# A two-layer hybrid decoder step: state-space outputs written in step order, three state products moved ahead of the last tables, the gate's first products placed among the last steps, heads and angle tables reordered

### What is the reference?

```python
# layer 0: 16 query heads in 4 groups, window 128, one learned sink per head
scores = einsum(q, k) * HEAD_DIM**-0.5          # masked to the window
probs  = softmax(concat([scores, sink]))[..., :-1]
x = x + einsum(probs, v) @ w_o
x = x + conv_ffn(rmsnorm(x))
# layer 1: 64 channel groups of 16, one complex state of 64 per group
h  = rmsnorm(x)
bu = einsum(h, bb)                               # into the states
x_t = ab * x_(t-1) + bu_t                        # complex recurrence over the 512 tokens
y  = real(einsum(x_t, c)) + d_skip * h
z  = gelu(y) @ w_glu                             # 1024 -> 2048
x  = x + z[:, :1024] * sigmoid(z[:, 1024:])
x  = x + conv_ffn(rmsnorm(x))
```

### What does the change do?

Five things are changed.

1. **Decode scores.** POOL copies the decode queries into `q_pair`, with zeros in the rows of the other head, so 16 matmuls of 128 rows by 8 columns replace 32 of 64 by 4; the first 8 stand in the last qkv unit, the others behind `query_stat(7)`. The decode values become 16 matmuls of 128 by 128 weights in place of 32 of 128 by 64. The sinks of the decode rows come in 8 transfers in place of 16.
2. **Attention order.** TensorE: the first half of the next scores goes ahead of `reciprocals(j)`, which now follows `turn(2j+1)`. ACT: `recips_out(j)` follows the second head's copy. DVE: `weights(j)` goes ahead of `attn_out(j-1)`. The first six of the eight input tiles of wo's unit 0 are multiplied ahead of `pv(6)` and `pv(7)` (three each), and its last tile behind the first three of unit 1 (`two_units`).
3. **Angle tables.** The six doublings are cut into 17 pieces of at most 128 elements a row and interleaved with the output tables (`E_CHUNKS`).
4. **State-space order.** `states_in(1)` goes ahead of the last R and T, `table_outputs(0)` (the Toeplitz half of `outputs`) ahead of the second turn of the responses, and S of parts 1, 3, 5, 7 uses banks 0-1, of parts 2, 4, 6 banks 2-3. BOTH goes from 6 to 5, so that ACT copies both halves of the sixth turned table. Both decays are made early. Six of the eight input tiles of glu's unit 0 stand ahead of the last three `turn_outputs`.
5. **z in step order.** z is written with the 64 chunks of one step next to each other. The residual update of x (L1522) reads and writes x with a stride of 8 words in exchange, in two instructions for one.

```diff
-        BOTH = 6
+        BOTH = 5
+        E_CHUNKS = (((0, 0, 1), (1, 0, 1)), ((2, 0, 1), (3, 0, 1)), ((3, 1, 2), (4, 0, 1)), ((4, 1, 4),),
+                    ((5, 0, 2),), ((5, 2, 4),), ((5, 4, 6),), ((5, 6, 8),))
+        def v_bank(j):
+            return 2 if j and j % 2 == 0 else 0
...
+            def pair_queries(p):
+                if p == 0:
+                    pool.wait_ge(sem("ks_turned"), 2)
+                    after(pool.memset(q_pair[:], 0.0))
+                pool.wait_ge(sem("q_rstd"), p + 1)
+                pool.wait_ge(evac, 2 + (8, 12)[p])
+                for e in range(2):
+                    ...
+                    ins.then_inc(sem("q_paired"), 1)
...
+            def double_angles(lev, c):
+                n = 1 << lev
+                m = min(GP, P // n)
+                q = slice(c * m, (c + 1) * m)
+                ...
             for j in range(NJ):
                 ...
                 pool.dma_start(c_scr[j], t[:]).then_inc(sem(f"c_out{j % 2}"), 16)
+                for lev, first, last in E_CHUNKS[j]:
+                    for c in range(first, last):
+                        double_angles(lev, c)
-            for lev in range(6):
-                ...
...
                 attn_turn(2 * j, ...)
                 if j == 0:
                     sample_scores()
-                recips_out(j)
                 if j + 1 < NPR:
                     attn_exp(2 * j + 2)
                 attn_turn(2 * j + 1)
+                recips_out(j)
...
-                    stt(tiles(x, it), glu_out[:], 0.5, tiles(x, it), ALU.mult, ALU.add)
+                    stt(xs, glu_out[:, 0:SEQ].rearrange("p (s c) -> p s c", s=CH), 0.5, xs, ALU.mult, ALU.add)
+                    stt(xd, glu_out[:, SEQ:TOK], 0.5, xd, ALU.mult, ALU.add)
...
+            def two_units(name, hi, lo, k0, ready, lead):
+                unit_part(name, 0, 0, hi, lo, k0, KT - 1, ready)
+                unit_part(name, 0, 1, hi, lo, 0, lead, ready)
+                unit_part(name, 0, 0, hi, lo, KT - 1, KT, ready)
+                unit_part(name, 0, 1, hi, lo, lead, KT, ready)
+                rest(name, hi, lo)
...
             for j in range(NPR):
                 if j:
                     turn(2 * j)
-                reciprocals(j)
                 if j + 2 < NPR:
                     scores(j + 2, 0)
                 turn(2 * j + 1)
+                reciprocals(j)
                 if j + 2 < NPR:
                     scores(j + 2, 1)
+                if j == NPR - 2:
+                    unit_part("wo", 0, 0, op_hi, op_lo, 0, 3, (op_ready, 0))
+                elif j == NPR - 1:
+                    unit_part("wo", 0, 0, op_hi, op_lo, 3, 6, (op_ready, 0))
                 pv(j)
-            stage("wo", op_hi, op_lo, (op_ready, 0))
+            two_units("wo", op_hi, op_lo, 6, (op_ready, 0), 3)
...
                 if j == 4:
                     turn_responses(0)
-                if j == BOTH - 1:
                     states_in(0)
-            states_in(1)
+                if j == 6:
+                    states_in(1)
+            table_outputs(0)
             turn_responses(1)
+            states_in(2)
+            state_outputs(0)
```

More of the change, by code:

```diff
@@ L204, in trunk_program @@
         rsb = [sq[1], sqs]
-        skip_d = [place(f"skip_d{h}", GROUPS * GC // 2, at=(REC, CC + 2048)[h])[0] for h in range(2)]
+        skip_d = [place(f"skip_d{h}", GROUPS * GC // 2, at=(REC, MASKS)[h])[0] for h in range(2)]
         vrot = [place(f"vrot{b}", JQ * NC, at=REC + 1024 * b)[0] for b in range(2)]
@@ L210, in trunk_program @@
         resp_t = rstd[:, 0:512]
-        decay = [sq[0][:, 0:JQ * NC], rstd[:, 0:JQ * NC]]
+        decay = [sq[0][:, b * JQ * NC:(b + 1) * JQ * NC] for b in range(2)]
         zst = [place(f"zst{b}", 2 * JQ * NC, at=CC + 2048 * b)[0] for b in range(2)]
@@ L1473, in _ @@
                 b = j % 2
[L1474 removed]
+                v = [ps[:, v_bank(j) + ri, 0:288].rearrange("p (q c) -> p q c", q=JQ) for ri in range(2)]
                 e = [t[:].rearrange("p (q c) -> p q c", q=JQ) for t in rots[j % ROTS]]
@@ L1568, in norm_stat, with rest @@
                 ins.then_inc(stat_done, 1)
+            def rest(name, hi, lo):
+                with pe.Fori(1, INFO[name][3] // 2) as n:
+                    for b in range(2):
+                        unit(name, n, b, hi, lo)
+            def two_units(name, hi, lo, k0, ready, lead):
[4 more added lines that the diff above has]
+                rest(name, hi, lo)
             def stage(name, hi, lo, ready):
@@ L1577, in stage @@
                 unit(name, 0, 1, hi, lo)
-                with pe.Fori(1, INFO[name][3] // 2) as n:
-                    for b in range(2):
-                        unit(name, n, b, hi, lo)
+                rest(name, hi, lo)
             pe.sem_inc(units_done, 2)
@@ L1669, in keys_turn, with sample_scores, sample_stat @@
                 ins.then_inc(sem("ks_turned"), 1)
+            def sample_scores(p):
+                pe.wait_ge(sem("q_paired"), 2 * p + 2)
+                pe.wait_ge(sem("ksT_new"), 1)
+                pe.wait_ge(sem("ksT_done"), 2)
+                for n in range(NS):
+                    c0 = n * HEADS + 8 * p
+                    ins = pe.matmul(ps[:, 6, 256 + c0:256 + c0 + 8], ksT[:, (2 * n + p) * P:(2 * n + p + 1) * P],
+                                    q_pair[:, c0:c0 + 8], start=True, stop=True)
+                ins.then_inc(sem("s_scored"), 1)
+            def sample_stat():
+                pe.wait_ge(sem("qn_sq_done"), 1)
+                pe.matmul(ps[:, 6, 16:17], qn_sq[:], ones[:, 0:1], start=True, stop=True).then_inc(sem("qn_stat"), 1)
             for u in range(12):
```

194 lines of the change are left out of this document (96 added, 98 removed).

### What does the profiler show before the change?

One profiled execution on the slowest core, in us unless ns is written; L12 is line 12 of the kernel. 1 busy time (PEld: TensorE's weight loads), 2 busy tenths in 40 slices (PEclk: granted clock), 3 DMA queues, 4 the chain that ended last, 5 costly groups with the idle time before them and its releaser, 6 DMA issues. The chain is left out here.

```text
span 1167.7 us, 25260 instructions
## 1 busy us (share of the span) xinstructions
PE 1116.0 (96%) x9826; PEld 1092.5 (94%) x9826; DVE 725.3 (62%) x1132; ACT 458.3 (39%) x752; POOL 397.2 (34%) x624
## 2 busy tenths in 40 slices
PE   5999879999999999799998889999999999999998
PEld 5998669999999999799997779999999999999998
DVE  5874745688875258877436944457777433777632
ACT  5424773454442134344344333335444312444310
POOL 7013007999998879700337840000000000000000
PEclk9998999999999999899999999999999999999999
DMA  8322002333353332423756523222223322222322
GB/s 260 127 73 65 2 1 75 132 119 126 128 190 136 122 122 77 144 90 110 271 154 192 135 86 99 90 90 72 92 95 102 112 69 90 90 90 90 117 86 100
DMA packets 47959, 129.05 MB, mean 111 GB/s; under 512 B 12320, under 2 KB 17680, under 8 KB 47904
## 3 DMA queue, kind: packets, MB, share of 16 engines
q1 hardware_dynamic: 42272, 114.68, 30.1%
q0 software_dynamic: 5632, 13.63, 3.7%
HBM read 109.79 MB, written 18.21 MB: 110 GB/s over the span
## 5 line engine op out<-in xcount | busy, mean ns | idle before, releaser
L1547 PE MATMUL ps<-hx_hi,w_hi 128*128 128x260 f32 x1600 | 457.4, 286 | 22.5 <-DVE w_lo L1032 18.4
L1549 PE MATMUL ps<-hx_hi,w_lo 128*128 128x260 f32 x1600 | 454.4, 284 | 0.0
L1548 PE MATMUL ps<-hx_lo,w_hi 128*128 128x260 f32 x1600 | 453.2, 283 | 0.0
L722 ACT ACTIVATE w_hi<-w_raw 128x1024 fp32r<-128x1024 f32 (+1 forms) x156 | 175.6, 1126 | 445.7 <-PE ps L1549 441.4
L1547 PEld LDWEIGHTS ps<-hx_hi,w_hi 128*128 128x128 f32 x1600 | 303.7, 190 | 25.9 <-DVE w_lo L1032 11.9
L1549 PEld LDWEIGHTS ps<-hx_hi,w_lo 128*128 128x128 f32 x1600 | 303.6, 190 | 0.0
L1548 PEld LDWEIGHTS ps<-hx_lo,w_hi 128*128 128x128 f32 x1600 | 303.5, 190 | 0.1
L1032 DVE TENSOR_TENSOR w_lo<-w_raw,w_hi 128x1024 fp32r<-128x1024 f32 (+1 forms) x156 | 208.6, 1337 | 98.1 <-ACT w_hi L722 97.9
L1547 PE MATMUL ps<-hid_hi,w_hi 128*128 128x260 f32 x704 | 199.1, 283 | 0.5 <-DVE hid_lo L1372 0.5
L1548 PE MATMUL ps<-hid_lo,w_hi 128*128 128x260 f32 x704 | 198.7, 282 | 0.0
L1549 PE MATMUL ps<-hid_hi,w_lo 128*128 128x260 f32 x704 | 198.7, 282 | 0.0
(11 more groups left out here) (284 smaller groups left out, 1576.3 us busy)
## 6 DMA issues: line engine op xcount, KB each, us to landing
w_raw<-in_wup SPq DMA_DIRECT2D x88, 512.0 KB, 3.3
w_raw<-in_wdn SPq DMA_DIRECT2D x32, 704.0 KB, 4.1
w_raw<-in_wglu SPq DMA_DIRECT2D x16, 512.0 KB, 3.4
w_raw<-in_wqkv SPq DMA_DIRECT2D x12, 512.0 KB, 3.4
w_raw<-in_wo SPq DMA_DIRECT2D x8, 512.0 KB, 3.3
g_scr<-rec POOLq DMA_DIRECT2D x8, 512.0 KB, 3.1
c_scr<-rec POOLq DMA_DIRECT2D x8, 512.0 KB, 3.3
wst<-g_scr SPq DMA_DIRECT2D x8, 512.0 KB, 7.7
```

The lines of the kernel that those rows point to most:

```text
L722: act.activation(w_hi[b][:, 0:kt * P], w_raw[b][:, 0:kt * P], ACT.Copy).then_inc(hi_done, 1)
L1547: pe.matmul(out, wh, xh, start=(k == 0), stop=False)
L1548: pe.matmul(out, wh, xl, start=False, stop=False)
L1549: ins = pe.matmul(out, wl, xh, start=False, stop=(k == kt - 1))
```

### What were the times without the change?

| | |
|---|---|
| Time, median of 3 runs | 1167.6 us (1167.45 to 1169.94) |
| Profiled execution | 1169.49 us, span 1167.7 us |
| TensorE busy | 1116.0 us (96%) |
| DVE busy | 725.3 us (62%) |
| ACT busy | 458.3 us (39%) |
| POOL busy | 397.2 us (34%) |
| DMA moved | 129.05 MB |

### Faster or slower?

Change in run time: -1.8%.

Four executions of the changed kernel took 1144.48 to 1153.15 us, median 1146.8; four of the kernel before beside them 1167.45 to 1169.94, median 1168.7. The ratio is 0.9821, 95% interval 0.9804 to 0.9838: 21.9 us faster. The forecast was 1140 in a range of 1131 to 1150. The median lies in that range and 7 us above the forecast, outside the narrower 1136 to 1144 that the forecast itself was given. 1.1 of the 7 us is the base: the forecast started from 1167.6, and the kernel before took 1168.7 here. The experiments had to find the rest.

What follows compares the result with a forecast made beforehand. It took TensorE, busy nearly everywhere, as the bound. Attention 14.0, angle tables 8.8 and state-space layer 5.5, less 0.5 at the gate, made 27.8 us faster: 1140 us, range 1131 to 1150, own range 1136 to 1144.

Steps and rivals of the forecast that it cites:

- Attention start: Decode scores and first response: 1.9 us less score work, 0.75 us idle removed, perhaps half clock avoided; 4.5 us gained.
- rival 3: Clock stays up entering attention and layer 1, and the Toeplitz table lands earlier: 1136 us; chance 0.1.
- Pairs 1 to 5: Attention pairs: period 7.82 to 6.7 us gains 5.6; decode weights cost 1.2, decode values 1.3; net 3.1 us.
- Attention end: Last two attention pairs up to the first wo matmul: wo matmuls fill TensorE's waits; 7.0 us gained.
- Angle tables: Up stage, 466 to 490 us: short POOL pieces remove TensorE's stall and its half clock; 8.8 us gained.
- Layer 1 and gate: State-space layer gains 5.5 us from entry, steps and tail; the gate's last strided x update loses 0.5.
- Toeplitz wait: State-space entry: TensorE waits 2.7 us for the table's transfer, leaving 0.4 us gained at DVE's fifth part.
- The steps: State-space steps: less DVE work cuts the period from 6.03 to 5.5 us; three full steps gain 1.6.
- number 2: Attention stays in a ring at 7.5 us a pair, half clock at 107 stays: 1146 us; chance 0.12.
- number 1: Toeplitz table wait at layer 1's entry, with low clock, cancels the layer's gain: 1145.5 us; chance 0.12.
- Number 4: Up stage: angle pieces spread the stall through DVE-POOL locking, 4 to 5 us stay: 1144.5 us; chance 0.08.
- number 5: Pieces make POOL late with the angle table, so layer 1 starts late: slower, up to 1181 us; chance 0.03.

Runs made afterwards that it cites:

- second profile: The changed kernel, unaltered, profiled again in a later run: 1143.77 us; that run's median was 1148.84 us, ratio 0.9831 to the kernel before.
- first profile: The profiled execution of the changed kernel's first four, the slowest of them: 1153.15 us, span 1151.4.
- narrow-values run: Changed kernel with decode values back as 64 instructions with 64-wide stationary sides: 1145.94 us, ratio 0.9805 to the kernel before.
- three runs: The changed kernel, unaltered, measured three times against the kernel before: medians 1146.8, 1148.84 and 1146.17 us, ratios 0.9821, 0.9831 and 0.9821.
- run of the angle table alone: Kernel before with only the angle table cut into 17 pieces between the output tables: 1158.73 us, ratio 0.9914.
- run with the late Toeplitz half: Changed kernel with part 0's Toeplitz half back behind the second turn of responses and states in of part 2: 1148.0 us, ratio 0.9812.
- last version: Changed kernel with all-column decode scores (moved) and values, late Toeplitz half, z in token order, decode-weight turn one head later: 1140.67 us, ratio 0.9759.
- first version with all columns: Changed kernel with decode products streaming all remaining columns instead of 8, first eight score products moved beside the others: 1143.17 us, ratio 0.9779.

### Why was the prediction right, and where it was off?

Against the profile of before, the second profile of the changed kernel (clock 0.998) gains 25.7 us in the span, the first (0.989) 16.3. Term by term, the second profile first:

- **Attention start**, from `query_stat(6)` to the end of the first value product: 18.6 us before, 14.6 and 19.4 after. Forecast 4.5 faster; 4.0 faster and 0.8 slower. This is the step that was mis-sized most. 5.17 us for the scores was a duration taken across a fall of the clock. I subtracted from it a full-clock estimate and called 1.9 us a saving of work; at one clock the work is the same. The 1.9 was clock, and 4.5 leaned towards the case in which the clock stays up. That case is rare. Fifteen executions of the changed kernel have 4.6 to 27.6 us at 1.2 GHz, median 13.8, so 6.9 us lost, where I had counted about 1 at the start and 1.6 at layer 1. With the product of 1138.6 and the 1.8 us around the span, the kernel would take 1140.4 with no 1.2 GHz at all. So the forecast is the time of a clock that stays up, and rival 3, which named that case, got a tenth and 1136.
- **Pairs 1 to 5**: from the first value product's end to the sixth's, 41.5 before, 40.0 in the second profile: 1.4, not 3.1. Five periods of 7.82 was too much for before: without the decode work its five pairs average 7.67. Now the waits of 0.41 to 1.01 for ACT keep them at 6.97 in place of 6.7, so five pairs gain 3.5 and not 5.6. The decode values took 3.74, 0.117 an instruction, not 3.3 (0.4 more). In return the wait for the decode weights cost 0.4 more than before and not 1.2, because the old order had not hidden it, as this line of before shows: 0.85 us of waiting. ACT's decode copy of 0.27 stands behind the first head's copy and makes three of the 0.41 waits.

```profile
136.93 0.30 PE L1713 MATMUL ps<-ident,s_pr 128*128 128x128 f32 x1 [0.85 <-DVE s_pr L1314]
```

- **Attention end**: 16.1 before; 13.8, less 4.3 of wo, after: 6.6 faster, forecast 7.0.
- **Angle tables**: 9.8 us between the first gap of up00 and the waiting response of layer 1 (388.9 to 379.1), forecast 8.8. POOL was 26 us later with the table than worked out in the first profile and 18 in the second. The pieces are not why: the 90 of 128 elements took 0.62 us in the mean, as counted. POOL began its tables at 180.24 and 172.54, where 14 us earlier than before would have been 165.3, so 15 and 7 us of it are there. The rest I did not separate. It stayed hidden.
- **Layer 1 and gate**: 162.6 to 157.8, 4.8 faster, forecast 5.0. The sum is right by luck, for its terms are not. The fifth scans end 2.1 us earlier behind the waiting response (35.84 before, 33.70 now), where 0.4 was forecast: the Toeplitz wait was priced as if DVE stood behind it. The steps gained 0.07 a period (6.03 to 5.96), not 0.5. The tail and the gate gave 2.5 in place of 3.0. In the steps, the kernel before stood at two limits within 0.1 us of each other: DVE's own instructions, 6.03, and the ring through POOL. I had looked at DVE's 6.03, TensorE's 5.45 and POOL's 5.35 each by itself. But POOL's six operations, 4.75, start when the scans end, and the next scans end 1.13 after the last of the six. Shortening DVE's work only let the scans start early and stretch. Now "never idle" is true of DVE and misleading: the scans wait inside their own duration.

The terms sum to 26.6. The start of the kernel was 1.0 us later in this profile (1.16 in the first; not in the narrow-values run, 101.03 against 101.05; I don't know why), which leaves about the 25.7. The median of the fifteen executions has 9.2 us more at 1.2 GHz than this one, 4.6 us lost, and that makes 21: inside the 20.0 to 22.4 of the three runs.

The Trainium skill, "SBUF — State Buffer", section "Who interferes with whom", says that a DVE instruction with both inputs in SBUF and a GpSimd instruction that reads SBUF cannot run at once. I weighed it for the angle pieces, where it cost nothing, and left it out in layer 1, where it decides: the scans, with both inputs in SBUF, grow from 1.26 to 1.69 us when they start 0.56 us before POOL's sum ends, and take 1.26 again with one of POOL's products out. The trace agrees.

The Trainium skill, "TensorE: Matmul & The Clock Gate", section "LDWEIGHTS (loading the stationary operand)", would have the 32 full-width decode values cost what 64 half-width ones did. The runs show 3.74 against 1.98 us at full clock, and 1.4 us between the two medians. The measurement decides against it for these.

Of the rivals, the half clock in number 2 came true while its other half (7.5 a pair) did not; number 1's wait came true at its place and not at its price. Their times, 1146 and 1145.5, lie nearer to the 1146.8 than the forecast does, but neither for its own reason. Number 3's condition is nearest to the second profile, which took 1143.77 and not 1136. Number 4 fell in the run of the angle table alone, and number 5 did not come near.

### What carries over to other kernels?

Before a duration goes into a difference, look up the granted clock of its stretch; two rows at different clocks can't be subtracted. An engine that is never idle may still be waiting: compare each instruction's duration with the shortest one of its form, and follow the ring over both engines. Multiply span by mean clock before comparing two executions: what is left is nearer to what the edit did. It is no proof, since a stretch at the lower clock in which TensorE would have waited anyway costs nothing, as in the run with the late Toeplitz half.

### What did the runs show that I had not expected?

- An instruction with a 128 by 128 side takes the same 0.117 us with 8 columns streamed and with 72. The clock did not treat them alike. With 8 columns it fell in each of eight profiles, between the two halves of the 32 score instructions (at about 105 us) or behind them (at about 110), with TensorE never idle there. With 72 it stayed at 1.00 there in all three.
- The spread over executions of one kernel is mostly clock: fifteen of the changed kernel lie between 1143.77 and 1153.15 with clocks of 0.998 down to 0.988, five of the last version, with wide scores and values, within 0.45 us. But five of the first version with all columns still spread over 2.8 us, with clocks of 0.997 to 1.000.
- Two scans that start under a POOL operation took 1.67 us for 1.26, while DVE was shown busy throughout.
